# Moving a root, constants, sinks, shifted quarters and a third query step in a two-layer encoder kernel

**Profile.** How to read it: one execution, slowest core, us unless ns; L and a number is a source line. 1 busy time by engine, 2 the same in 40 slices (tenths; PEclk the granted TensorE clock), 3 DMA queues, 4 the chain that set the end, 5 groups by cost and what they waited for, 6 DMA issues and landing times.

```text
span 540.8 us, 8206 instructions; the slowest of 8 cores (532.2 to 540.8 us)
## 1 busy us (share of the span) xinstructions
PE 491.0 (91%) x2908; PEld 425.7 (79%) x2908; DVE 359.5 (66%) x679; ACT 282.3 (52%) x672; POOL 161.6 (30%) x195
## 2 busy tenths in 40 slices
PE   2969979999999999999988898989999897797996
PEld 2969769899898998998956576757786797796874
DVE  3599425557476758451189878797537799958764
ACT  4563262434334344422197977697617634666732
POOL 0445302314132414131034543346010066632000
PEclk9979998999999999999999999999999999989899
DMA  7766867536457384258998994100760356823132
GB/s 202 235 226 201 206 200 252 187 104 191 142 178 250 108 256 137 58 141 175 249 216 198 289 224 90 57 22 29 234 248 6 112 144 213 234 97 118 40 116 78
DMA packets 51674, 87.36 MB, mean 162 GB/s; under 512 B 8306, under 2 KB 30962, under 8 KB 51634
## 3 DMA queue, kind: packets, MB, share of 16 engines
q1 hardware_dynamic: 51634, 86.85, 56.2%
HBM read 68.01 MB, written 16.38 MB: 156 GB/s over the span
## 4 chain that ended last, share of the span: by engine, by line
PE 64%; DVE 17%; ACT 6%; DMA 4%; issue 4%; SPq 2%; POOL 2%; DVEq 0%; ACTq 0%; POOLq 0%
PE bank L937 33%; PE bank L1322 6%; DMA in_w_raw<-in_w_in 3%; DVE da_neg_max L1181 3%; DVE stock L1900 2%; PE bank L1578 2%; PE bank L1577 2%; PE bank L1576 2%; PE bank L1303 2%; DVE heads L1913 2%; PE bank L106 2%; PE bank L108 2%; PE bank L107 2%; DVE da_first L1220 2%; PE bank L1284 1%
## 5 line engine op out<-in xcount | busy, mean ns | idle before, releaser
L729 POOL TENSOR_TENSOR in_stage<-in_direct,in_rotated 128x256 f32<-128x256 f32 (+1 forms) x36 | 33.3, 925 | 146.8 <-DVE in_rotated L822 135.7
L937 PE MATMUL bank<-in_hn_lo,stock 128*128 128x256 f32 x256 | 73.6, 287 | 0.0
L641 ACT ACTIVATE in_rounded<-in_stage 128x256 fp32r<-128x256 f32 (+1 forms) x36 | 15.2, 423 | 103.7 <-POOL in_stage L729 94.0
L1181 DVE TENSOR_REDUCE da_neg_max<-bank 128x1 f32<-128x512 f32 (+1 forms) x96 | 49.8, 572 | 11.1 <-PE bank L1288 7.5
L937 PE MATMUL bank<-in_hn_hi,stock 128*128 128x256 f32 x256 | 51.1, 297 | 4.5 <-DVE in_u L763 4.5
L1084 POOL TENSOR_SCALAR da_second<-da_second,da_weight 128x512 f32<-128x512 f32 (+2 forms) x48 | 30.3, 652 | 82.9 <-DVE da_weight L1212 82.9
L937 PE MATMUL bank<-stock,in_hn_lo 128*128 128x512 f32 x128 | 50.7, 396 | 0.0
L937 PEld LDWEIGHTS bank<-in_hn_lo,stock 128*128 128x128 f32 x256 | 50.0, 195 | 0.1
L937 PE MATMUL bank<-second_home,stock 128*128 128x256 f32 x256 | 47.5, 282 | 0.0
L106 PE MATMUL bank<-hn_hi,stock 128*128 128x256 f32 (+1 forms) x144 | 43.3, 301 | 3.9 <-DVE stock L1900 2.2
L937 PEld LDWEIGHTS bank<-in_hn_hi,stock 128*128 128x128 f32 x256 | 42.9, 202 | 4.8 <-DVE stock L570 4.7
(11 more groups left out here) (244 smaller groups left out, 1372.3 us busy)
## 6 DMA issues: line engine op xcount, KB each, us to landing
in_w_raw<-in_w_in SPq DMA_DIRECT2D x23, 512.0 KB, 5.2
raw<-in_w_in SPq DMA_DIRECT2D x18, 512.0 KB, 4.5
stock<-k SPq DMA_DIRECT2D x32, 256.0 KB, 9.3
in_xt<-in_xt SPq DMA_DIRECT2D x28, 256.0 KB, 4.1
in_x_rows<-in_x_rows SPq DMA_DIRECT2D x12, 512.0 KB, 5.6
k<-in_rounded SPq DMA_DIRECT2D x32, 128.0 KB, 4.3
k<-in_stage SPq DMA_DIRECT2D x32, 128.0 KB, 3.9
v<-in_stage SPq DMA_DIRECT2D x16, 256.0 KB, 4.8
```

What stands on the lines that cost most here:

```text
L641: act.activation(rounded[r % ROUNDS][:, 0:n], stage[i % STAGES][:, 0:n].bitcast(F32), ACT.Copy).then_inc(rounded_ready, 1)
L729: pool.tensor_tensor(stage[i % STAGES][:, 0:n].bitcast(F32), direct[r % 2][:, 0:n], rotated[r % 2][:, 0:n], ALU.add).then_inc(roped, 1)
L937: mm = pe.matmul(bank, still, moving, start=(k == 0 and n_pass == 0), stop=(k == KT - 1 and n_pass == 2))
L1181: top = dve.tensor_reduce(neg_max[u % 2][:, m, span:span + 1], s_bank[s % 4][:, inside:inside + keys], AX.X, ALU.max, negate=True)
```

**Old kernel.**

| what | value |
|---|---|
| median of 3 runs | 544.16 us (543.98 to 548.3) |
| profiled execution | 542.54 us, span 540.8 us on the slowest core |
| TensorE / VectorE / ScalarE / GpSimd busy | 491.0 / 359.5 / 282.3 / 161.6 us |
| 25 to 31 us: TensorE busy, granted clock | 2.71 us, 0.92 |
| 31 to 45 us: TensorE, VectorE busy, granted clock | 12.79 us, 13.73 us, 0.79 |
| 434 to 445 us: TensorE, VectorE, ScalarE busy | 10.77, 10.69, 3.48 us |
| 455 to 461 us: TensorE, VectorE, ScalarE busy | 3.64, 5.80, 2.30 us |
| start of the quarters in two consecutive query steps | 455.90 and 459.35 us |
| two copies of sinks and their negation, VectorE | from 440.58 to 442.76 us |

**Task.**

```python
def layer_ab(h, w_in, w_out, ...):                 # first layer
    q, k, v, u, gate = split(h @ w_in)
    q, k = apply_rope(q), apply_rope(k)
    a = diff_attention(q, k, v, lam)               # chunk-causal, all earlier keys
    b = multiscale_pool(u, pool_w, pool_scale)
    return (concat(a, b) * silu(gate)) @ w_out

def layer_c(h, w_in, w_out, sinks, cos, sin):      # second layer
    q, k, v, gate = split(h @ w_in)                # 16 query heads, 2 key/value heads
    q, k = apply_rope(q), apply_rope(k)            # x*cos + rotate_half(x)*sin
    o = swa_sinks(q, k, v, sinks)                  # window of two 64-token chunks
    return (o * silu(gate)) @ w_out

for i in range(2):
    hn = rmsnorm(h, norm_pre[i])
    h = h + rmsnorm(layer[i](hn), norm_post[i])    # x is 2048 x 1024, float32
```

**Change tried.** The first layer's root of the own tokens moves on ScalarE from behind a weight split to the step before, and two weight pieces are loaded ahead of token chunks. The constants are loaded in seven steps instead of one. The sinks are prepared in the first layer's output stage. In the second layer ScalarE copies the four shifted quarters out of the bank with their sign and scale, and VectorE multiplies them with sin in one instruction. A third query step and a fourth weight piece go into the output stage, the query step in front of the halo tile's transposes. Splits run five steps ahead instead of four, roundings of queries three steps behind instead of two.

```diff
-NEXT, AHEAD = 3, 2
+NEXT, AHEAD = 4, 3
...
-    roots_at = {1: 0, 5: 1, ...
+    constants_at = {11 + n: n for n in range(7)}
+    roots_at = {5: 1, ...
...
             load_tables(0)
-            for n in range(CHUNKS0, CHUNKS0 + XTS):
+            load_piece(RAWS)
+            load_chunk(CHUNKS0)
+            load_piece(RAWS + 1)
+            for n in range(CHUNKS0 + 1, CHUNKS0 + XTS):
                 load_chunk(n)
-            loaded_pieces = RAWS
+            loaded_pieces = RAWS + 2
...
-                if i == 9:
-                    sp.dma_start(lam_in[:], a["diff_lambda"].rearrange("a n d -> a (n d)").to_broadcast([P, 4 * HD])
-                                 ).then_inc(loaded, 16)
...
+                if i in constants_at:
+                    load_constant(constants_at[i])
...
                 if i >= 1 and ropes(i - 1):
                     round_off(i - 1)
+                if i <= 1:
+                    for piece in split_at[i]:
+                        split(piece)
                 if i in chunk_at:
                     chunk_hi(chunk_at[i])
+                    if i == 0:
+                        roots(0)
...
             for i in range(STEPS0):
                 if i <= 1:
-                    chunk_lo(chunk_at[i])
-                if i in (0, 1):
                     for piece in split_at[i]:
                         split_rest(dve, piece, w_lo_ready)
-                if i == 2:
+                    chunk_lo(chunk_at[i])
+                if i == 0:
                     take_u(0)
                     take_u(1)
                     scale_table(0)
...
-                project1(pe, c, i, c.p1_bank[i % 2][:, 0:OWN])
+                project1(pe, c, i, [*c.p1_bank, y_bank[0]][i][:, 0:OWN])
...
-    LEAD, LAG = 4, 2
+    LEAD, LAG = 5, 3
...
+            def shift_halves(r):
+                i = rope_steps[r]
+                n, bank = width(i), step_bank(i)
+                factor = 1.0 if i == K1_STEP else HD ** -0.5
+                act.wait_ge(product, i + 1)
+                if r >= 2:
+                    act.wait_ge(roped, r - 1)
+                for src, dst, sign in ((0, 32, 1), (32, 0, -1), (64, 96, 1), (96, 64, -1)):
+                    last = act.activation(rotated[r % 2][dst:dst + 32, 0:n], bank[src:src + 32, 0:n], ACT.Copy, scale=sign * factor)
+                last.then_inc(shifted, 1)
...
                 if kind == "step":
+                    for r in rounded_at.get(n, ()):
+                        first(r)
+                    if n < FIRST_SLOT_AFTER:
+                        split(n + LEAD)
+                    if n in rope_steps:
+                        shift_halves(rope_steps.index(n))
...
-                    if n - LAG in rope_steps:
-                        first(rope_steps.index(n - LAG))
...
+                dve.wait_ge(shifted, r + 1)
                 dve.scalar_tensor_tensor(direct[r % 2][:, 0:n], bank[:, 0:n], factor, cos[:, tok], ALU.mult, ALU.mult)
-                for src, dst, sign in ((0, 32, 1), (32, 0, -1), (64, 96, 1), (96, 64, -1)):
-                    rot = dve.scalar_tensor_tensor(rotated[r % 2][dst:dst + 32, 0:n], bank[src:src + 32, 0:n], sign * factor,
-                                                   sin[src:src + 32, tok], ALU.mult, ALU.mult)
-                rot.then_inc(rotations, 1)
+                dve.tensor_tensor(rotated[r % 2][:, 0:n], rotated[r % 2][:, 0:n], sin[:, tok], ALU.mult).then_inc(rotations, 1)
...
                     if n == V1_STEP:
-                        take_sinks()
+                        dve.wait_ge(c.sinks_ready, 2)
```

More of the change, by code:

```diff
@@ L281, in input_projection @@
     column_copy_at = {7: 0, 9: 1}
-    roots_at = {1: 0, 5: 1, at["v", 1, 1]: 2} | {last_step[b - 1]: b for b in range(3, CORES)}
+    constants_at = {11 + n: n for n in range(7)}
+    roots_at = {5: 1, at["v", 1, 1]: 2} | {last_step[b - 1]: b for b in range(3, CORES)}
     tables_at = {5: 1, at["v", 1, 1]: 2} | {last_step[b - 1]: b for b in range(3, CORES)}
@@ L446, in load_tables, with load_constant @@
                 sp.dma_start(table_tile(b), a["rope_own"] if b == 0 else a["rope"][b - 1]).then_inc(tables_loaded[b % 2], 16)
+            def load_constant(n):
+                if n == 0:
+                    sp.dma_start(lam_in[:], a["diff_lambda"].rearrange("a n d -> a (n d)").to_broadcast([P, 4 * HD])
+                                 ).then_inc(loaded, 16)
+                elif n == 1:
+                    sp.dma_start(subln_in[:], a["diff_subln"].rearrange("a p -> p a")).then_inc(loaded, 16)
+                    sp.dma_start(c.pool_scale[:], a["pool_scale"].rearrange("a (g p) -> p (a g)", p=P),
+                                 allow_slow_non_contiguous=True).then_inc(loaded, 16)
+                elif n == 2:
+                    sp.dma_start(c.sinks[:], a["c_sinks"].to_broadcast([P, HEADS1])).then_inc(loaded, 16)
+                    sp.dma_start(c.hidden[:], a["hidden"]).then_inc(loaded, 16)
+                elif n == 3:
+                    sp.dma_start(hide_first[:], a["hide_first"]).then_inc(loaded, 16)
+                    sp.dma_start(edges[:], a["pool_edge"]).then_inc(loaded, 16)
+                elif n == 4:
+                    sp.dma_start(c.pool_w[:], a["pool_w"]).then_inc(loaded, 16)
+                    sp.wait_ge(zeroed, 5)
+                else:
+                    halo = d[("halo_hi", "halo_lo")[n - 5]]
+                    sp.dma_start(halo.rearrange("p a m q -> p (a m) q")[:, :, HALO:2 * HALO],
+                                 c.mask_all[HD:P, 0:HALO].bitcast(F32).unsqueeze(1).to_broadcast([HD, HEADS, HALO])).then_inc(loaded, 16)
             def store_query(i):
@@ L685, in run_scalar @@
                     act.activation(to, to, ACT.Silu).then_inc(gate_ready, 1)
-                for piece in split_at.get(i, ()):
+                for piece in split_at.get(i, ()) if i > 1 else ():
                     split(piece)
@@ L1507, in run_vector @@
                     w_rest(dve, n, w_ready)
+            for half in range(2):
+                rows = slice(half * HD, (half + 1) * HD)
+                own = c.sinks[rows].rearrange("p (k u m) -> p k u m", k=2, m=2)[:, :, :, half]
+                dve.tensor_copy(c.sink[rows], own)
+                dve.tensor_scalar(c.neg_sink[rows], own, -1.0, None, ALU.mult).then_inc(c.sinks_ready, 1)
             dve.wait_ge(rows_loaded, 16 * NT + 32)
@@ L1676, in layer1 @@
         wt_lo = [sb(f"wt_lo{r}", [P, UN * P], F32R) for r in range(2)]
-        neg_sink, sink = sb("neg_sink", [P, 2, UN]), sb("sink", [P, 2, UN])
+        neg_sink, sink = c.neg_sink, c.sink
         small = {n: [sb(f"{n}{r}", [P, UN]) for r in range(4)]
@@ L1692, in layer1 @@
         ss, ln, rstd = sb("ss", [P, NT, 4]), sb("ln", [P, NT]), sb("rstd", [P, NT])
-        tables, gain_loaded = c.tables1_loaded, c.sem("l1_gain_loaded")
+        tables = c.tables1_loaded
         w_hi_ready, w_ready, product = c.sem("l1_w_hi_ready"), c.sem("l1_w_ready"), c.product1
+        shifted = c.sem("l1_shifted")
         rotations, roped, doubled = c.sem("l1_rotations"), c.sem("l1_roped"), c.sems("l1_doubled", 3)
@@ L1699, in layer1 @@
         gate_copied, gate_ready = c.sem("l1_gate_copied"), c.sem("l1_gate_ready")
-        sinks_ready = c.sem("l1_sinks_ready")
         scores, maxed, capped, floored, exped = (c.sem("l1_" + n) for n in ("scores", "maxed", "capped", "floored", "exped"))
@@ L1712, in layer1 @@
         K_ROPE = rope_steps.index(K1_STEP)
+        rounded_at = {}
+        for r, i in enumerate(rope_steps):
+            rounded_at.setdefault(min(i + LAG, GATE1_STEP + 1), []).append(r)
         def group(r):
@@ L1759, in run_sync @@
             sp.wait_ge(w_ready, STEPS - RAWS - NEXT + 1)
-            sp.dma_start(g_post[:], bcast_row(a["norm_post"][1], DM)).then_inc(gain_loaded, 16)
+            sp.dma_start(g_post[:], bcast_row(a["norm_post"][1], DM)).then_inc(tables, 16)
             for t, (at, rows) in enumerate(TOKENS1):
@@ L1800, in run_gpsimd @@
                         add(rope_steps.index(n))
-                    if n - LAG in rope_steps:
-                        rest(rope_steps.index(n - LAG))
+                    for r in rounded_at.get(n, ()):
+                        rest(r)
                 elif kind == "slot" and 1 <= n <= BATCHES:
@@ L1882, in run_scalar @@
                         split_y(1)
-                elif kind == "split":
+                elif kind == "split" and FIRST_SLOT_AFTER + LEAD <= n < STEPS:
                     split(n)
@@ L1960, in split_y @@
                 dve.tensor_tensor(y_lo[half], o_halves[half], y_hi[half].bitcast(F32), ALU.subtract).then_inc(y_ready, 1)
[L1962 to L1968, removed]
             dve.wait_ge(tables, 32)
@@ L2003, in run_vector @@
                     split(n - 1)
-            split(STEPS - 1)
-            dve.wait_ge(gain_loaded, 16)
+            dve.wait_ge(tables, 48)
             for t in range(NT):
@@ L2146, in build @@
```

(3 more changed lines are left out.)

**Effect.** Slower: a run takes 3.0% more time than it did.

The change made the kernel slower: the median was 560.01 us (557.87 to 563.6, four executions), and that of the kernel before 544.07 us beside it, a ratio of 1.030 with an interval of 1.025 to 1.035.

The account below looks back on a forecast made before the run. It took TensorE's early wait and VectorE's 3.45 us per query step in the second layer as the bounds. 544.2 - 4.5 (first layer) + 2 (second layer net) = 541.7 us; predicted 541.5 us, range 536 to 547.

Parts of the forecast that it names:

- The second layer costs plus 2 us net, as the loop binds in only some steps: Second layer: slower ScalarE loop, late rotations and lighter VectorE together were expected to add 2 us net.
- sum of 4.0 us per step: Second layer's loop: multiply 0.9, addition 1.76, doubling issues 2.33, landing 4.5, split 1.04, quarters 1.6; 12.1 us per three steps.
- the bad case of 6 us before the first scores: Strongest opposing case: the loop binds every step, costing 6 us before first scores; the start gives only 3; time 547 us.
- The rotations start some 5 us later: Second layer: rotations start only after the halo tile and a table load, some 5 us later than before.
- The loop runs through the weight's transfer: Second layer: ScalarE does split, then quarters, in order; the split's weight load is issued behind the doubling three steps earlier.
- VectorE sets the pace, so a lighter VectorE helps: Second layer: VectorE sets 3.45 us per query step; moving quarters to ScalarE lowers it to about 2.1 us.
- The third query step gives 0.8 us and costs 0.9: Third query step fills 0.8 us of waiting; a third split ahead of the first tiles' rests gives about 0.9 back.
- The first layer gives 4.5 us: First 45 us: earlier root and weight transfer save about 3.5 us of TensorE's wait and 1 us of lower clock.
- The spread constants and early sinks are worth nothing: Constants loaded in more steps and sinks prepared earlier: worth nothing further off the path.
- The granted clock: Counted only in the first layer: 1 us gained from the lower granted clock (0.79) that followed TensorE's wait.

**Why the prediction was wrong.**

It gave 541.5 us, a little faster, and the change measured 560.01 us against 544.07 us, a ratio of 1.030.

**The main cause.** In each step of the second layer ScalarE now makes the shifted quarters, which everything after them needs, and it makes them behind two things that wait for DMAs: the rounding of an older doubled query and the split of a weight several steps ahead. Both DMAs are issued by SyncE behind doublings that wait for earlier rotations, so the rotation waits for itself by way of two queues. The measure is the stretch from the output stage's first transpose to the end, as the median of the cores: 124.6 us before, 137.8 us with the change. With the third query step taken out, the kernel with this order took 136.0 us; with the quarters and the copies first and the split last it took 123.8 us, with the same instructions on every engine (medians of the executions 553.85 and 541.04 us). The second cause is the third query step with its longer lead and lag: in the mended order the stretch was 128.9 us, and 123.8 without it. The two do not add up simply: in the order of the change the third step cost only 1.8 us (136.0 to 137.8).

The stretch falls into four parts, each a median of the cores in us: from the transposes to the first quarters, from the first to the ninth and last quarters, from there to the first exponential, and from there to the end.

| kernel | to first quarters | nine quarters | to first exponential | to the end |
|---|---|---|---|---|
| before | 13.7 | 33.3 | 3.8 | 73.8 |
| the whole change | 19.1 | 35.9 | 7.2 | 75.5 |
| the change with the split last | 18.0 | 29.4 | 6.3 | 75.3 |
| without the third step, order of the change | 15.9 | 43.2 | 4.9 | 71.9 |
| without the third step, split last | 14.9 | 31.7 | 4.7 | 72.6 |

The order on ScalarE is paid for mainly between the first and the last quarters (43.2 against 31.7 us, and 35.9 against 29.4 us with the third step). The third step is paid for in front of the first quarters, before the first exponential and after it; between the quarters it gives a little back (29.4 against 31.7 us). Against the kernel before, the late start with 5.4 us and the way to the first exponential with 3.4 us are the larger parts of the loss. Between the quarters it is 2.6 us, since with the split last this part is shorter than before (29.4 against 33.3 us).

- *The second layer costs plus 2 us net, as the loop binds in only some steps.* This is the step that failed. The loop (quarters, addition, doubling, landing, split) was named, with durations that held (quarters 1.53 us for 1.6, landing 3.9 us for 4.5, addition 1.65 us for 1.76), and its sum of 4.0 us per step stood above the 3.45 us of before. Then it was discounted without a row for that, and one net figure of 2 us stood for the loop, the late start of the rotations and the relief of VectorE together. Even the bad case of 6 us before the first scores was about half of the 11.3 us measured before the first exponential. The stretch grew by 13.2 us.
- *The rotations start some 5 us later.* That held: on the slowest core the first quarters began 19.1 us after the first transpose, and the first rotation before began after 13.3 us. But the sum gave these 5.8 us no price of their own. The third query step in front of the halo tile's transposes makes 3.2 us of them (15.9 us without it); the rest lies on ScalarE, whose first quarters stand behind two splits and a table load (433.16 to 436.61 us).
- *The loop runs through the weight's transfer.* Only in part. The forecast missed the second wait in front of the quarters, the rounding. On the slowest core the doubled key held ScalarE for 5.9 us and raw weights for 2.6 us in all; over the eight cores it was 2.7 to 5.9 us for the key and 2.6 to 7.6 us for the weights, with nearly equal medians. With roundings two steps behind instead of three they waited 13.1 us and the stretch stayed at 137.6 us. The Trainium skill, page "TensorE: Matmul & The Clock Gate", section "Architectural detail: the array is 16× 32×32, not 1× 128×128", says that the queues of ScalarE and VectorE are strictly first in, first out; the traces agree, as the product of the key step was done by 440.2 us and its quarters began at 448.68 us, behind a rounding and a split that waited for their DMAs.
- *VectorE sets the pace, so a lighter VectorE helps.* It did set the pace before, busy without a gap at 3.45 us per query step. Its work fell to about 2.1 us, and then it stood 5.10 and 7.18 us for ScalarE's quarters. With the order mended and no third step, the quarters on ScalarE (and the sinks prepared early) gave a stretch of 123.8 us, and the first layer's part alone, with the quarters on VectorE and the sinks as before, 123.4 us: the relief was worth nothing measurable. In that kernel consecutive query steps came 3.46 us apart, as ScalarE itself now had about 3.2 us of work in each (quarters 1.53, split 1.05, rounding 0.63 with some overlap) and SyncE 2.9 us. The next engines in the chain were nearly as long as the one relieved.
- *The third query step gives 0.8 us and costs 0.9.* The 0.9 us held: TensorE waited 0.9 us for the rests in front of the first query step. More was missed than the start of the rotations. The first scores need the fourth query's rest, which GpSimd now does one step later, and TensorE stood 9.6 us for it. And the key is now the fourth tile to be doubled, not the third, so its doubling waits for the first query's rest: SyncE stood 5.8 us there, and the doubling began 2.6 us after the key had been added. In the mended order the third step, the lead and the lag together cost 5.1 us; they were not separated.
- *The first layer gives 4.5 us.* Too much. The first layer's part alone measured 2.6 us (ratio 0.9952). The estimate was read from the slowest core, where TensorE waited 4.5 us for the u product; on the eight cores that wait was 1.6 to 4.7 us, and after the change a wait of 2.1 to 2.7 us with no named releaser stood in its place. Its direction was right.
- *The spread constants and early sinks are worth nothing.* Nothing measured speaks against it; neither was run alone.
- *The granted clock* was no term in the second layer's sum. With the whole change it was 0.948 to 0.961 over the cores, against 0.976 to 0.985 before. On the slowest core it was 0.65 between 465 and 480 us, where TensorE was busy for 5.36 of 15 us. That part may well follow from the waits: with the split last the range over the cores was 0.970 to 0.983. It can hardly be what lengthened the stretch, which was 137.6 us also with the roundings two steps behind, at 0.962 to 0.977. Already at 390 to 400 us the clock was 0.81 to 0.90 on all eight cores with the whole change, with TensorE busy throughout. It was 1.00 there on all cores of the kernel before and of seven kernels with parts of the change; four of these run the same instructions up to there and began the transposes at 409.1 to 410.7 us (median), not 412.8. So some 2 to 4 us lie ahead of the stretch that no other kernel showed; why the clock fell there stays open.

**What to carry to other kernels.**

When work is moved to an engine that has time to spare, look at what stands in front of it in that engine's order, not at its busy share: an instruction on the critical chain goes ahead of every instruction that waits for a DMA. If a loop through several queues adds up to more per step than the present pace, give it a price of its own, and a late start another, instead of one net figure: here the forecast was 2 us, and the late start alone was over 5 us. And read an expected gain from all cores, since the slowest core's wait may be the exception.

**What the runs showed of the hardware that was not expected.**

- A copy of 32 partitions by 256 out of a bank on ScalarE took 0.37 to 0.38 us, about what the 128x256 gate copy took (0.38 us): a quarter of the partitions is not cheaper.
- SyncE's queue needed 2.33 us to issue the four doublings and 0.57 us for a weight, 2.9 us per step in all. TensorE's query step of 256 tokens takes 2.9 us at full clock (24 products, three in 0.36 us), so at that pace the queue would have no slack.
- Waits of TensorE without a named releaser, 2.1 to 4.0 us, stood in the first 60 us of every kernel with the earlier root, on all eight cores; before, only two cores had any (1.9 and 0.4 us). No run told what they are.
